# Row tiles tracked by quarters, final-weight products on GpSimd and an early square-root table in a two-layer trunk

### Which function is being tuned?

```python
def rmsnorm(x, g):
    xf = x.astype(jnp.float32)
    y = xf * lax.rsqrt(jnp.mean(xf * xf, axis=-1, keepdims=True) + EPS)
    return (y * g.astype(jnp.float32)).astype(x.dtype)

def layer(x, ...):
    h = rmsnorm(x, norm_g)
    proj = jnp.einsum('btd,de->bte', h, w_in)      # [a_in | a_gate | u | v | b_gate]
    ...
    a_out = pool_mix(ctx, ...) * jax.nn.silu(a_gate)
    b_out = chunk_mix(u, rmsnorm(v, v_norm_g), w_s, b_s) * jax.nn.silu(b_gate)
    y = x + jnp.einsum('bte,ed->btd', jnp.concatenate([a_out, b_out], axis=-1), w_out)
    ...

def reference(...):
    for l in range(2):
        yp, ... = layer(yp, ...)
    y_prompt = rmsnorm(yp, final_norm_g)
    ...
```

### What does the change do?

Each row tile's buffer becomes four, one for each 256 columns, and the adds, squares and products of the last stage name those that they touch. The product with the final weights goes to GpSimd where it is 512 columns wide; the last tile's two pieces of 256 columns stay on VectorE. In the last item a square root of a constant is put on ScalarE ahead of the u stage's first product, so that the table of the root is loaded there. The whole diff:

```diff
--- before.py
+++ after.py
@@ -278,6 +278,8 @@
             "vns": ["vnf_q0"], "tmp_s": ["vnf_q1"], "psc_bc": ["vnf_q2"], "sq_s": ["vnf_q3"],
         }
 
+        for i in range(NSLOT):
+            ALIAS[f"x{i}"] = [f"x{i}_{q}" for q in range(4)]
         ALIAS["Tp0"] = ["Tp0_", "hb0", "hb1"]
         ALIAS["Tp1"] = ["Tp1_", "hb1", "hb2"]
 
@@ -421,8 +423,9 @@
         def xslot(G, i):
             return (G * TPG + i) % NSLOT
 
-        def xbuf(G, i):
-            return buf(f"x{xslot(G, i)}")
+        def xbuf(G, i, c=slice(0, D)):
+
+            return buf(f"x{xslot(G, i)}")[c.start // 256:c.stop // 256]
 
         def xap(G, i):
             return xg[:, xslot(G, i), :]
@@ -832,7 +835,7 @@
                 a = self.cols(i)[p]
                 S.emit(ACT, lambda h: h.activation(out=junk[:, 0:c.stop - c.start], in_=xa, func=AF.Square, scale=RD,
                                                    accum_out=ssx[:, a:a + 1]),
-                       reads=[xbuf(self.G, i), buf("ssx")], writes=[buf(f"ssx_{a}"), buf("vscr")])
+                       reads=[xbuf(self.G, i, c), buf("ssx")], writes=[buf(f"ssx_{a}"), buf("vscr")])
 
             def cols(self, i):
                 return (self.c0 + i, self.c1 + i, self.c2)
@@ -861,8 +864,8 @@
 
             def times_g(self, i, c):
                 xa = xap(self.G, i)[:, c]
-                S.emit(DVE, lambda h: h.tensor_tensor(out=yt[:, i % 2, c], in0=xa, in1=g_bc[:, c], op=ALU.mult),
-                       reads=[xbuf(self.G, i), buf("g_bc2")], writes=[buf(f"yt{i % 2}{j}") for j in self.quarters(c)])
+                S.emit(POOL if c.stop - c.start == 512 else DVE, lambda h: h.tensor_tensor(out=yt[:, i % 2, c], in0=xa, in1=g_bc[:, c], op=ALU.mult),
+                       reads=[xbuf(self.G, i, c), buf("g_bc2")], writes=[buf(f"yt{i % 2}{j}") for j in self.quarters(c)])
 
             def quarters(self, c):
                 return range(c.start // 256, c.stop // 256)
@@ -1063,6 +1066,9 @@
                                                       op=ALU.mult),
                        reads=[pfb, buf(f"mix{4 + hh}")], writes=[buf(f"mix{4 + hh}")])
 
+            if nx is None:
+                S.emit(ACT, lambda h: h.activation(out=fix_t[:, 0:1], in_=epsb[:, :], func=AF.Sqrt), reads=[buf("epsb")],
+                       writes=[buf("fix_t")])
             pool_mm(3)
             u_mm(0)
             banks = [bankF.alloc() for _ in range(4)]
@@ -1095,7 +1101,7 @@
                 pf, pfb = bank
                 xa = xap(G, i)[:, c]
                 S.emit(DVE, lambda h: h.tensor_tensor(out=xa, in0=pf[:, 0:c.stop - c.start], in1=xa, op=ALU.add),
-                       reads=[pfb, xbuf(G, i)], writes=[xbuf(G, i)])
+                       reads=[pfb, xbuf(G, i, c)], writes=[xbuf(G, i, c)])
 
             def out_cols(i, c):
                 bank = bankF.alloc()
```

### What does the profiler show before the change?

One profiled execution on the slowest core, in us unless ns is written; L12 is line 12 of the kernel. 1 busy time (PEld: TensorE's weight loads), 2 busy tenths in 40 slices (PEclk: granted clock), 3 DMA queues, 4 the chain that ended last, 5 costly groups with the idle time before them and its releaser, 6 DMA issues.

```text
span 452.6 us, 7818 instructions; the slowest of 8 cores (450.7 to 452.6 us)
## 1 busy us (share of the span) xinstructions
PE 427.7 (95%) x2375; PEld 197.8 (44%) x2375; DVE 304.3 (67%) x650; ACT 176.3 (39%) x297; POOL 146.4 (32%) x241
## 2 busy tenths in 40 slices
PE   2989989999999999999999999999999999999990
PEld 1434445444444444444444444444444444444440
DVE  1666736667985677867586766767666655867665
ACT  2434144374124813348132841137313642324063
POOL 8454002610044554641047262171005200470000
PEclk9999999999999999999999999999999999999996
DMA  7999999990608833720646004010130004310013
GB/s 200 171 169 168 225 252 199 176 159 19 89 6 157 161 60 86 252 76 2 89 149 230 4 4 94 1 30 3 30 65 2 1 1 93 140 70 5 1 74 113
DMA packets 35833, 43.28 MB, mean 96 GB/s; under 512 B 27256, under 2 KB 27888, under 8 KB 34224
## 3 DMA queue, kind: packets, MB, share of 16 engines
q0 software_dynamic: 4288, 20.45, 23.9%
q1 hardware_dynamic: 5296, 14.88, 10.3%
q10 hardware_dynamic: 26208, 7.45, 8.9%
HBM read 42.19 MB, written 10.09 MB: 116 GB/s over the span
## 4 chain that ended last, share of the span: by engine, by line
PE 89%; ACT 3%; DVE 2%; DMA 2%; issue 1%; POOL 1%; ACTq 0%; another core or an unknown queue 0%; DVEq 0%; POOLq 0%
PE pF L543 59%; PE pF L1088 22%; DMA xg<-x 2%; PE pF L1058 2%; PE pF L1020 2%; ACT vscr L833 1%; PE pT L573 1%; PE pT L510 1%; DVE xg L1097 1%; PE pF L573 1%; ACT hT L881 1%; PE pF L1049 1%; DVE vn_sb L644 0%; PE pF L460 0%; PE pT L672 0%
## 5 line engine op out<-in xcount | busy, mean ns | idle before, releaser
L543 PE MATMUL pF<-hT,win 128*128 128x512 bf16 x1024 | 231.3, 379 | 1.5 <-DVE vn_sb L644 1.3
L543 PEld LDWEIGHTS pF<-hT,win 128*128 128x128 bf16 x1024 | 98.6, 98 | 117.2 <-issue 3.7
L1088 PE MATMUL pF<-wout,mix 128*128 128x512 bf16 (+1 forms) x520 | 113.5, 376 | 1.5 <-DMA wout<-wout_h 1.3
L1088 PEld LDWEIGHTS pF<-wout,mix 128*128 128x128 bf16 x520 | 50.0, 98 | 60.2 <-issue 3.4
L1097 DVE TENSOR_TENSOR xg<-pF,xg 128x512 f32<-128x512 f32 (+1 forms) x65 | 44.3, 682 | 31.8 <-PE pF L1088 29.9
L543 PE MATMUL pF<-win,hT 128*128 128x512 bf16 x256 | 56.8, 379 | 0.0
L488 ACT ACTIVATE vscr<-xg 128x1024 bf16<-128x1024 f32 x40 | 42.2, 1056 | 37.0 <-DVE xg L1097 24.7
L500 ACT ACTIVATE hb<-xg,ssx 128x1024 bf16<-128x1024 f32 x28 | 30.7, 1141 | 59.5 <-PE pF L1088 55.7
L451 POOL TENSOR_SCALAR ssx<-ssx 128x1 f32<-128x1 f32 (+3 forms) x24 | 9.7, 403 | 135.4 <-ACT vscr L488 127.4
L629 ACT ACTIVATE vscr<-pF 128x512 f32<-128x512 f32 x32 | 19.1, 597 | 70.6 <-PE pF L543 57.9
L451 POOL TENSOR_SCALAR ss<-ss 128x4 f32<-128x4 f32 (+1 forms) x34 | 10.4, 307 | 96.7 <-DVE ss L632 96.3
(11 more groups left out here) (113 smaller groups left out, 347.4 us busy)
## 6 DMA issues: line engine op xcount, KB each, us to landing
win<-win_h POOLq DMA_DIRECT2D x8, 1024.0 KB, 45.6
y<-xg SPq DMA_DIRECT2D x12, 512.0 KB, 3.1
xg<-x SPq DMA_DIRECT2D x9, 512.0 KB, 5.5
wout<-wout_h POOLq DMA_DIRECT2D x4, 1024.0 KB, 33.3
xg<-x POOLq DMA_DIRECT2D x7, 512.0 KB, 47.5
win<-win_h POOLq DMA_DIRECT2D x4, 256.0 KB, 13.7
win<-win_h POOLq DMA_DIRECT2D x2, 512.0 KB, 19.9
y<-hT SPq DMA_DIRECT2D x4, 256.0 KB, 2.1
```

The costliest lines, as they stand in the source:

```text
L543: r = h.matmul(out=out_ap, lhsT=lhsT(k), rhs=rhs(k), start=(k == 0), stop=(k == 7))
L1088: r = h.matmul(out=pf[:, 0:w], lhsT=mix[:, k, i * 128:(i + 1) * 128], rhs=wout[l][:, hf, k, c0:c0 + w], start=(k == 0), stop=(k == 7))
```

### How long did it take before?

| | before |
|---|---|
| time, median of 3 (lowest to highest) | 455.48 us (455.07 to 455.79) |
| the profiled execution's own time | 454.13 us |
| its span on the slowest core | 452.6 us (450.7 to 452.6 over the cores) |
| TensorE matmul busy | 427.7 us, 95% of the span |
| VectorE, ScalarE, GpSimd busy | 304.3, 176.3, 146.4 us |

### What was expected?

The prediction took a loop of VectorE and ScalarE to bind the last stage. Table load -1.28 and last tile's quarters -0.7 sum to -1.98 us, so 455.48 becomes 453.5 us, within 452.8 to 454.6.

### What happened to the run time?

About level: a run takes 0.47% less time than it did.

The changed kernel takes 453.73 us (median of 8 executions, 452.96 to 454.60), the kernel before 455.92 us in the same series. The ratio is 0.9953, 95% interval 0.9939 to 0.9967, which is 2.1 us less (0.0047 of 455.92).

A forecast was written before the change was run, and what follows sets the result against it.

The forecast's parts named there:

- The matrix engine doesn't set the pace of the last stage: Last stage: the products with the output weights end at 441.07 us, the last add of a row tile starts at 447.09.
- The load is worth 1.28 us: First root of the last stage: it waits for a table load that idle ScalarE can hide in the u stage; -1.28 us.
- The products on GpSimd count for nothing: Last stage: 0.69 us products leave VectorE's queue but are not on the VectorE-ScalarE loop; counted as nothing.
- can follow the first one at once: Last tile: by quarters the second add need not wait for the first square; part of the -0.7 us.
- The quarters change nothing in the first three tiles: Tiles 0 to 2: the mean still stands between the two adds and waits for the first square; no change.
- The last tile gains 0.7 us: Last tile: second square starts at about 445.62 us, not 446.31, moving everything behind it by about -0.7 us.
- GpSimd needs about 1.04 us for a product: Last stage: GpSimd's time for a 128x512 product with the weights, about 1.04 us.
- The spare time before the scaling: Last stage: GpSimd's second product would be done roughly 0.5 us before the scaling wants it.
- The other side that it named: VectorE slows GpSimd's products to over 2.6 us; next adds 1 us later in three tiles, 456.5 us; slower 0.04.

### Why was the prediction right?

The forecast was 453.5 us (452.8 to 454.6), 2.0 us less; 453.73 us was measured, 2.1 us less by the ratio. The main cause is the one that it put first: **the table of the square root was loaded inside the loop of VectorE and ScalarE that paces the last stage, and the early root (of a constant, ahead of the u stage) takes that load out.** With the early root alone, the stage (first add to last add) fell from 18.02 to 16.74 us, 1.28 us of the 2.01 us that the whole change takes off it, and 1.28 us is what the load lasts.

What the prediction said, point by point:

- *The matrix engine doesn't set the pace of the last stage.* Right: its last products end some 4 us before the last add starts even in the changed kernel (441.93 and 445.94 us).
- *The load is worth 1.28 us.* Right to the hundredth: with the early root alone the time from the first tile's first add to the second tile's first add fell from 5.80 to 4.52 us, give or take 0.01 on all eight cores. The Trainium skill's page ScalarE: Activation LUTs, section What ACT_TABLE_LOAD costs, gives 1283 ns for the load itself, and the trace agrees with 1.28 us; the page's 2.66 us in all, with a drain, is not what this chain paid: 1.28 us is all that came back when the load was taken out of it.
- *The products on GpSimd count for nothing.* Right for the first three tiles, where the product ran in the shadow of the square: with all products back on VectorE their periods (from a tile's first add to the next tile's) are the same within 0.01 us, by the median of the cores. Wrong for the last tile. There the product stood between the first two adds in VectorE's program order, and in the kernel before it ended at the same moment as the square's sum (445.57 us), which the prediction read as the only wait; its own sentence, that the second add "can follow the first one at once", needs the product gone. With the products back on VectorE the stage is 0.22 us longer.
- *The quarters change nothing in the first three tiles.* Nearly: each period is 0.06 to 0.07 us shorter, also with the products on VectorE, because the second add no longer waits for the first half's product on its own engine and starts 0.12 us, not 0.18, behind the start of the mean (the small VectorE step between the two adds). That makes 0.20 us in all.
- *The last tile gains 0.7 us.* It gained 0.53 us (3.07 to 2.54 us from its first add to its last). The missing 0.17 us is VectorE's product of 256 columns, which took 1.30 us in place of 0.42 beside GpSimd's product and held up the mean behind it. With that product moved behind the last add, where GpSimd is done, the stage is 0.18 us shorter.
- *GpSimd needs about 1.04 us for a product.* It took 1.27. The row that was read is that of additions which read one buffer twice, two columns apart; where GpSimd reads two different buffers, an addition of 512 columns takes 1.26 us too. The spare time before the scaling wants the product was not the 0.5 us of the forecast but 0.17 to 0.22 us, which was still enough.

So the load was foreseen, but that the sum came out so closely is luck: two misses offset each other. 1.28 for the load, 0.53 in the last tile (not 0.70) and 0.20 in the others (not 0) make 2.01, where 1.98 was forecast. The other side that it named, VectorE holding up GpSimd until the scaling is late (456.5 us), did not come: GpSimd's products took 1.26 to 1.27 us each in the stage. What came was the reverse, in the last tile, where GpSimd held up VectorE. What the quarters are for was said only in part: they are the condition for GpSimd's products. With each row tile tracked as a whole again, the adds wait up to 1.64 us for a product of the other half, the stage takes 18.65 us, and the gain is gone (ratio 1.0007, 0.9994 to 1.0020).

One thing stays open. Part by part the whole times moved more than the stage: the early root alone had a ratio of 0.9952 (0.9938 to 0.9965) where 1.28 us make 0.9972, and the change without GpSimd's products 0.9945 (0.9932 to 0.9959) where 1.78 us make 0.9961. That surplus lies ahead of the stage, since nothing changed behind it. Part of it belongs to the measure, the slowest of eight cores: averaged over the cores, the span with the early root alone is 1.48 us shorter than that of the kernel before in the same series (449.66 and 451.14 us), 0.2 us more than the stage gives, which is little more than the scatter of the difference (about 0.14 us). Without GpSimd's products it is 2.35 us shorter (448.79 us), 0.57 more than the stage gives, and that is left open. The kernel with whole-tile waits has the early root too and no such surplus (451.70 us, 0.56 longer, its stage 0.63 longer), so the early root is not enough to make it. A repetition of the kernel before came out at 1.0003 (0.9993 to 1.0012), so that a shift between series was not shown, and the whole change at 0.9952 again, so that an effect of the early root ahead of its own place wasn't either. The whole times can't rank the three kernels that keep the gain (the early root alone, with the quarters, and the whole change); only the stage does.

### What carries over to other kernels?

In a tail where two engines hand a small value to and fro, look for what is done once inside the hand-over (here a table load of 1.28 us) and do it in an earlier idle stretch; work in the shadow of the other engine is worth nothing when moved, however much busy time it takes away (7 products off VectorE gave 0.22 us, all of it in the last tile, where one of them was not in that shadow). Before work goes to another engine, make the waits as fine as the pieces, or the fast engine waits for the slow one's piece that it doesn't need. Compare such kernels from a common point of the trace, the first instruction of the stage, since the start of the stage wandered by up to 4.3 us from core to core (426.22 to 430.56 in one execution of the changed kernel) and the stage itself by no more than 0.05.

### What did the runs show of the hardware?

- A VectorE product with both inputs in the on-chip memory (128x256, f32) took 1.30 us where it began 0.23 us into a GpSimd product, and ended 0.27 us behind that product's end; it takes 0.42 us otherwise. The adds that read one input from the matrix engine's accumulators kept their 0.69 us beside GpSimd products (from 431.66 us on, with GpSimd at work until 432.10). The Trainium skill's page SBUF — State Buffer, section SBUF: two separate sides, describes this as an exclusive lock, held for a whole instruction, between a GpSimd operation that reads this memory and a VectorE operation with two inputs there; for these two products the traces agree.
- GpSimd took 1.27 us for a multiplication of 128x512 in f32 and 1.04 us for an addition of that size; VectorE's time for the multiplication is 0.69 us. The operation alone can't be the reason: the additions of 1.04 us read one buffer twice, two columns apart, and an addition of 512 columns that reads two buffers took 1.26 us in the kernel before (on 16 partitions, the view of GpSimd's groups by line and form). Why they differ is not shown.

```profile
L722 POOL TENSOR_TENSOR smpb<-smp,vnf 16x512 bf16<-16x512 f32 x2 | 2.5, 1259 | 0.3
```

- A wait for an operation of its own engine that was already done cost VectorE about 0.06 us: the second add of a row tile started 0.18 us behind the mean's start with that wait (430.69 to 430.87 us in the kernel before, the product it waits for having ended at 430.56) and 0.12 us without it (431.54 to 431.66 us after the change).
